# Expert weights in 16 KB pieces, biases on two row groups, scatter in float32r: one change to a decoder-block kernel

## Chip, core and metric

The kernel runs on one core of one Trainium2 chip. The metric is device time in microseconds (us), from one launch, for the whole program. TensorE (PE in the profile) multiplies into PSUM; VectorE (DVE), ScalarE (ACT) and GpSimd (POOL) do the elementwise work; SyncE's queue (SPq) issues the transfers from memory. "L976" is line 976 of the kernel.

## The reference, cut to what matters

One decoder block over 256 tokens of width 1024, all float32: three gated token mixers and then a mixture of experts.

```python
x = x + merged @ w_out                      # gated sum of three mixers (the front stage)
xt = rms_norm(x, g_ffn)                     # 256 tokens
logits = xt @ w_router + b_router           # 32 experts, top 4 per token, softmax over the 4
for each expert e and its tokens xb:
    hh = xb @ w_gate_up[e] + b_gate_up[e]   # 1024 -> 2048
    glu, lin = split(hh);  glu = min(glu, 7);  lin = clip(lin, -7, 7)
    act = glu * sigmoid(1.702 * glu) * (lin + 1)
    y = act @ w_down[e] + b_down[e]         # 1024 -> 1024
    x[tokens] += top_w * y
```

Each expert has 8 MB of `w_gate_up` and 4 MB of `w_down`; over 32 experts that is 403 MB, read once.

## The kernel before

**Front stage.** The first 277 us hold the mixers, the router and the choice of experts. Weights come in 2 MB chunks into two buffers; each is split into two float32r parts (high and low), which TensorE multiplies in three products of float32r matmuls (L793).

**Expert stage.** All 32 experts are computed in turn, each for up to 64 tokens ("slots"). The weights of an expert are six chunks of 2 MB: four of `w_gate_up` (256 rows of 2048 numbers) and two of `w_down` (512 rows of 1024 numbers). They go through a ring of nine buffers: SyncE issues chunk m when TensorE has released chunk m-9 (`ring_free`), and TensorE waits on `ring_full` of a buffer before it multiplies from it. In a chunk of `w_gate_up` partition p holds rows p and 128+p of the chunk's 256, each a piece of 8 KB in memory; in a chunk of `w_down` it holds rows p, 128+p, 256+p and 384+p, four pieces of 4 KB.

**One expert on TensorE** (`expert`, L1023 on), in program order:

1. `bias_mms` (L964): the expert's row of `b_gate_up` is put into the two PSUM banks `ps_gate` and `ps_up` as the first term of their sums. The row is chosen by `expert_row`, 32 partitions of 0 and 1, times `bgu_sb` on 32 partitions: 4 float32 matmuls of 512 columns.
2. Chunks 0 and 1 of `w_gate_up` (`up_mms`, L976), then `scatter_back` of tile 0 of the expert before (L1012): 0/1 matrix times `y_sb`, which returns the 64 slots to 128 token rows; then chunks 2 and 3.
3. `gather` for the next expert (L948, L959, L954), with `scatter_back` of tile 1 inside.
4. A wait for VectorE's last product `act_h` (L1415), four transposes of it (L984), a wait for ScalarE's copy into `hT_sb` (L521), and then the two chunks of `w_down` (`down_mms`, L992).

A float32 matmul stands as two MATMUL instructions in the trace. In pairs with 64 output columns each the two `half`s lie in different column groups of the array.

**Around it.** VectorE's loop (L1431) makes the one-hot matrix of the expert after next, adds scatter tile 0 to the tokens (`sum_up`, L1419), does the four steps of the activation (`swiglu`, L1411 to L1415), makes the next `expert_row` (`make_row`, L1339) and adds scatter tile 1. ScalarE copies `ps_y` to `y_sb`, takes the sigmoid and copies the transposes. Nothing schedules this but the written order and the semaphores.

**Before expert 0**, `h2` (the tokens after their norm, natural layout) is made half by VectorE (L1364) and half by GpSimd (L511, L514); the bias of expert 0 is issued in two parts, around the rank matmuls (L1081 to L1085) that place tokens into slots.

**After the last expert** TensorE scatters both tiles, VectorE adds them and SyncE writes the output.

## Time and profile before

| | us |
|---|---|
| median of 3 runs | 1223.77 (1223.08 to 1226.0) |
| span of the profiled execution | 1220.3 |
| front stage, to the first expert matmul | 276.9 |
| expert stage, to the last down matmul | 276.9 to 1211.8 |
| end of the program behind it | 8.5 |
| busy: PE | 1165.7 |
| busy: DVE | 354.3 |
| busy: ACT | 259.2 |
| busy: POOL | 38.4 |
| DMA moved | 447.58 MB in 89883 packets, mean 367 GB/s |

A program reads the trace of one execution. The span is what lies between the first and the last instruction of the core; the median of the timed runs is 3.5 us more than that span. Busy shares are averages over stages with different limits, so the stages have to be read apart. A busy TensorE in the trace can include the time in which pipelined matmuls drain.

### The profile page before, as it was taken

How to read it: one execution, taken by the hardware profiler on the slowest of the kernel's cores; microseconds unless marked ns; L12 is line 12 of the kernel's file. 1: busy time of each engine (PE TensorE's matmuls, PEld its weight loads, DVE VectorE, ACT ScalarE, POOL GpSimd, SP SyncE). 2: the span in 40 equal slices, each digit the busy share in tenths (PEclk: the TensorE clock that was granted, in tenths of full speed). 3: DMA queues.
4: the chain of work that ended last, by engine and by line, in shares of the span. 5: the costliest groups of instructions: out<-in, count | busy, mean ns of one | idle time of the engine just before them, and what ended most of it. 6: DMA issues, size and time to landing. Idle time of an engine off the chain costs nothing.

```text
span 1220.3 us, 13623 instructions
## 1 busy us (share of the span) xinstructions
PE 1165.7 (96%) x5385; PEld 507.9 (42%) x5385; DVE 354.3 (29%) x552; ACT 259.2 (21%) x450; POOL 38.4 (3%) x48
## 2 busy tenths in 40 slices
PE   7999999999999999999999999999999999999996
PEld 5887788863333333333333333333333333333332
DVE  4766655742111111122111222211111111111112
ACT  7556566431111111111111111111111111111110
POOL 1000230210000000000000000000000000000000
PEclk9999999979999999999999999999999999999999
DMA  8544336797999999999999999999999999999995
GB/s 315 207 172 173 138 138 220 280 405 286 410 416 417 418 417 417 417 417 417 418 417 418 417 417 418 418 417 417 418 417 417 418 417 417 417 417 417 418 417 240
DMA packets 89883, 447.58 MB, mean 367 GB/s; under 512 B 4774, under 2 KB 5316, under 8 KB 57060
## 3 DMA queue, kind: packets, MB, share of 16 engines
q1 hardware_dynamic: 89860, 447.26, 90.9%
q8 instruction: 16, 0.26, 0.1%
q14 instruction: 7, 0.06, 0.0%
HBM read 446.20 MB, written 1.05 MB: 367 GB/s over the span
## 4 chain that ended last, share of the span: by engine, by line
PE 74%; SPq 15%; DMA 5%; ACT 4%; DVE 1%; issue 1%; DVEq 0%
PE psum L976 28%; PE psum L793 16%; SPq L408 14%; PE psum L992 14%; DMA ring_b<-in_w_gate_up 5%; PE psum L1012 4%; PE psum L964 4%; PE psum L948 4%; ACT buffers L521 2%; PE psum L954 1%; PE psum L771 1%; PE psum L959 1%; ACT stage_r L521 1%; DVE stage_r L1199 0%; PE psum L940 0%
## 5 line engine op out<-in xcount | busy, mean ns | idle before, releaser
L976 PE MATMUL psum<-ring_b,buffers 128*64 128x512 f32 x1712 | 383.0, 596 | 6.9 <-DMA ring_b<-in_w_gate_up 6.4
L1419 DVE SCALAR_TENSOR_TENSOR x_sb<-psum,wgt,x_sb 128x1024 f32<-128x1024 f32 x64 | 82.1, 1283 | 547.0 <-PE psum L1012 547.0
L976 PEld LDWEIGHTS psum<-ring_b,buffers 128*64 128x64 f32 x1712 | 116.6, 137 | 266.7 <-issue 247.7
L793 PE MATMUL psum<-stage_r,model_r 128*128 128x512 f32 x672 | 162.5, 398 | 4.4 <-DVE stage_r L1199 2.4
L992 PE MATMUL psum<-ring_b,buffers 128*64 128x512 f32 x672 | 150.2, 594 | 7.4 <-ACT buffers L521 7.4
L793 PEld LDWEIGHTS psum<-stage_r,model_r 128*128 128x128 f32 x672 | 125.6, 190 | 32.9 <-issue 4.4
L715 ACT ACTIVATE buffers<-buffers 128x512 f32<-128x512 f32 x32 | 20.2, 630 | 553.0 <-DVE buffers L1411 553.0
L1199 DVE TENSOR_TENSOR stage_r<-ring_a,stage_r 128x1024 fp32r<-128x1024 f32 x72 | 90.3, 1274 | 49.1 <-ACT stage_r L521 49.1
L992 PE MATMUL psum<-ring_a,buffers 128*64 128x512 f32 x352 | 80.4, 598 | 16.9 <-ACT buffers L521 16.9
L992 PEld LDWEIGHTS psum<-ring_b,buffers 128*64 128x64 f32 x672 | 47.8, 137 | 99.6 <-issue 89.8
L521 ACT ACTIVATE stage_r<-ring_a 128x1024 fp32r<-128x1024 f32 x72 | 75.4, 1056 | 62.8 <-PE psum L793 56.4
L1411 DVE TENSOR_SCALAR buffers<-psum 128x512 f32<-128x512 f32 x32 | 22.1, 692 | 188.3 <-PE psum L976 188.3
L976 PE MATMUL psum<-ring_a,buffers 128*64 128x512 f32 x336 | 75.7, 592 | 0.0
L1012 PE MATMUL psum<-y,scatter 64*128 64x512 f32 x256 | 72.0, 640 | 0.7 <-ACT y L521 0.7
L521 ACT ACTIVATE y<-psum 128x512 f32<-128x512 f32 x32 | 19.1, 597 | 230.7 <-PE psum L992 230.7
L521 ACT ACTIVATE buffers<-psum 128x512 f32<-128x512 f32 x96 | 54.0, 595 | 58.3 <-PE psum L954 34.7
L964 PE MATMUL psum<-bgu,expert_row 32*64 32x512 f32 x256 | 63.8, 615 | 0.0
L948 PE MATMUL psum<-probs,onehot 128*64 128x512 f32 x256 | 62.2, 608 | 0.0
L793 PE MATMUL psum<-stage_r,y_r 128*128 128x512 f32 x240 | 55.3, 390 | 0.0
L793 PEld LDWEIGHTS psum<-stage_r,y_r 128*128 128x128 f32 x240 | 44.9, 188 | 9.5 <-DVE stage_r L1199 0.3
L992 PEld LDWEIGHTS psum<-ring_a,buffers 128*64 128x64 f32 x352 | 23.7, 136 | 59.5 <-issue 47.8
L976 PEld LDWEIGHTS psum<-ring_a,buffers 128*64 128x64 f32 x336 | 24.1, 137 | 48.0 <-issue 48.0
(169 smaller groups left out, 551.4 us busy)
## 6 DMA issues: line engine op xcount, KB each, us to landing
ring_b<-in_w_gate_up SPq DMA_DIRECT2D x107, 2048.0 KB, 25.0
ring_b<-in_w_down SPq DMA_DIRECT2D x42, 2048.0 KB, 28.4
ring_a<-in_w_down SPq DMA_DIRECT2D x22, 2048.0 KB, 28.0
ring_a<-in_w_gate_up SPq DMA_DIRECT2D x21, 2048.0 KB, 23.0
ring_a<-in_w_in SPq DMA_DIRECT2D x11, 2048.0 KB, 8.0
ring_a<-in_w_mem_kv SPq DMA_DIRECT2D x2, 2048.0 KB, 7.5
ring_a<-in_w_br_sgu SPq DMA_DIRECT2D x1, 2048.0 KB, 7.7
ring_b<-in_w_out SPq DMA_DIRECT2D x1, 2048.0 KB, 8.6
```

The source lines that it names most:

```text
L408: sp.dma_start(cube(buffer(b), c), src).then_inc(ring_full[b], 16)
L521: return nc.scalar.activation(dst, src, ACT.Copy, **kw)
L715: nc.scalar.activation(sig, glu, ACT.Sigmoid, scale=ALPHA).then_inc(sig_done, 1)
L793: last = mm(bank[:, 512 * t:512 * (t + 1)], lhsT[a][:, c0 + c, t * P:(t + 1) * P], stages[i % STAGES][b][:, c, :], start=(first and c == 0 ...
L948: last = mm(ps_x[SLOTS * half:SLOTS * (half + 1), :], onehot[:, t, 0:SLOTS], h2[:, t, 512 * half:512 * (half + 1)], start=(t == 0), stop=( ...
L964: mm(bank[SLOTS * half:SLOTS * (half + 1), :], expert_row, bgu_sb[:, col + 512 * half:col + 512 * (half + 1)], start=True, stop=False)
L976: last = mm(bank[SLOTS * half:SLOTS * (half + 1), :], xg[:, x_chunk(kc):x_chunk(kc) + SLOTS], w[:, c, col + 512 * half:col + 512 * (half + ...
L992: last = mm(ps_y[SLOTS * half:SLOTS * (half + 1), :], hT_sb[:, P * c + SLOTS * k:P * c + SLOTS * (k + 1)], w[:, c, 512 * half:512 * (half ...
L1012: last = mm(dst[:, 512 * half:512 * (half + 1)], scatter[r][rows_, t * P:(t + 1) * P], y_sb[rows_, :], start=True, stop=True)
L1199: v.tensor_tensor(lo, step_weights(i), hi.bitcast(F32), ALU.subtract).then_inc(lo_done, 1)
L1411: v.tensor_scalar(glu, ps_gate, LIMIT, None, ALU.min).then_inc(glu_done, 1)
L1419: v.scalar_tensor_tensor(x3[:, t, :], src, wgt[:, bass.ds(e + E * t, 1)], x3[:, t, :], ALU.mult, ALU.add).then_inc(summed, 1)
```

## The change

**Chunks.** The rows of an expert's matrices go to partitions in another order: of each 512 rows, partition p holds rows 4p to 4p+3. A chunk of `w_gate_up` takes two neighbouring rows of the four (16 KB in one piece), a chunk of `w_down` all four (16 KB). The sizes, the count and the order of chunks stay. The tokens and the activation are written in the matching order: VectorE and GpSimd write `h2` and `act_h` with a step of 128 elements between neighbours in a row of four (`by_chunks`), so that the transposes see the right 128 columns.

**Bias.** `b_gate_up` is split: its gate half on partitions 0 to 31, its up half on partitions 32 to 63, and `expert_row` covers 64 partitions, so that the matmuls into `ps_gate` and those into `ps_up` use different row groups. They are issued for the next expert right behind the transposes of `act_h`, ahead of the wait for ScalarE's copy. For this VectorE makes the row before `swiglu` and not after it.

**Scatter.** ScalarE's copies of `ps_y` and of the scatter matrix become float32r. VectorE computes the rest `y_lo = ps_y - y_hi`, and each scatter tile is four float32r matmuls (high and low part, two halves) in place of two float32 ones. Some small tiles move into the space of `gv_bc` and `wsT`, which the front stage has left by then.

```diff
-        bgu_sb, bdown_sb = bgu_all[0:E, :], bdown_all[0:E, :]
+        bdown_sb = bdown_all[0:E, :]
+        bgate_sb, bup_sb = bgu_all[0:E, 0:F], bgu_all[E:2 * E, 0:F]
...
-        y_sb = sb("y", 512)[:, :]
-        scat_sb = sb("scatter", TURN * SEQ)
+        y_hi, y_lo = (sb(n, 512, F32R)[:, :] for n in ("y_hi", "y_lo"))
+        scat_sb = sb("scatter", TURN * SEQ, F32R)
...
         def up_src(e, k):
-            return w_gate_up[0, e][k * 2 * P:(k + 1) * 2 * P, :].rearrange("(c p) n -> p c n", p=P)
+            half, c = k // 2, 2 * (k % 2)
+            rows_ = w_gate_up[0, e][half * 4 * P:(half + 1) * 4 * P, :].rearrange("(p c) n -> p c n", p=P)
+            return rows_[:, c:c + 2, :]
         def down_src(e, k):
-            return w_down[0, e][k * 4 * P:(k + 1) * 4 * P, :].rearrange("(c p) n -> p c n", p=P)
+            return w_down[0, e][k * 4 * P:(k + 1) * 4 * P, :].rearrange("(p c) n -> p (c n)", p=P)
+        def by_rows(ap):
+            return ap.rearrange("q (p c) -> q p c", p=P)
+        def by_chunks(ap):
+            return ap.rearrange("q (c p) -> q p c", p=P)
...
-                nc.gpsimd.tensor_tensor(h2[:, t, 512:D], h2[:, t, 512:D], gffn_bc[:, 512:D],
-                                        ALU.mult).then_inc(h2_pool, 1)
+                nc.gpsimd.tensor_tensor(by_chunks(h2[:, t, 512:D]), by_chunks(h2[:, t, 512:D]),
+                                        by_rows(gffn_bc[:, 512:D]), ALU.mult).then_inc(h2_pool, 1)
...
-            def bias_mms(bank, col):
+            def bias_mms():
                 for half in range(2):
-                    mm(bank[SLOTS * half:SLOTS * (half + 1), :], expert_row,
-                       bgu_sb[:, col + 512 * half:col + 512 * (half + 1)], start=True, stop=False)
+                    a = slice(512 * half, 512 * (half + 1))
+                    to = slice(SLOTS * half, SLOTS * (half + 1))
+                    mm(ps_gate[to, :], expert_row[0:E, :], bgate_sb[:, a], start=True, stop=False)
+                    mm(ps_up[to, :], expert_row[E:2 * E, :], bup_sb[:, a], start=True, stop=False)
...
             def scatter_mms(t, r, dst=ps_add):
-                for half in range(2):
-                    last = mm(dst[:, 512 * half:512 * (half + 1)], scatter[r][rows_, t * P:(t + 1) * P],
-                              y_sb[rows_, :], start=True, stop=True)
+                for part_ in (y_hi, y_lo):
+                    for half in range(2):
+                        last = mm(dst[:, 512 * half:512 * (half + 1)], scatter[r][rows_, t * P:(t + 1) * P],
+                                  part_[rows_, :], start=(part_ is y_hi), stop=(part_ is y_lo))
...
                 pe.wait_ge(xg_out, e + 1)
-                if not first:
-                    pe.wait_ge(row_done, e + 1)
-                    bias_mms(ps_gate, 0)
-                    bias_mms(ps_up, F)
                 for k in range(PER_EXPERT):
                     if k == UP_CHUNKS:
                         after()
                         pe.wait_ge(h_done, e + 1)
                         hidden_transposes().then_inc(hT_done, 1)
+                        if not last_one:
+                            pe.wait_ge(row_done, e + 2)
+                            bias_mms()
                         pe.wait_ge(hT_out, e + 1)
...
-                v.tensor_tensor(act_h, ps_up, sig, ALU.mult).then_inc(h_done, 1)
+                v.tensor_tensor(by_chunks(act_h), by_rows(ps_up), by_rows(sig), ALU.mult).then_inc(h_done, 1)
...
+            def y_low_part(e):
+                dve.wait_ge(y_out, e + 1)
+                v.tensor_tensor(y_lo, ps_y, y_hi.bitcast(F32), ALU.subtract).then_inc(y_low, 1)
...
             with dve.Fori(1, E - 1) as e:
                 make_onehot(e + 1)
+                y_low_part(e - 1)
                 sum_up(e - 1, 0)
+                make_row(e + 1)
                 swiglu(e)
-                make_row(e + 1)
                 sum_up(e - 1, 1)
```

The order of instructions shows it at two places. On SyncE's queue, where the expert stage begins, the six chunks of expert 0 stand so before (destination, source, and the shape: partitions, pieces, numbers per piece):

```order
L408 DMA ring_b<-in_w_gate_up 128x2x2048
L408 DMA ring_a<-in_w_gate_up 128x2x2048
L408 DMA ring_b<-in_w_gate_up 128x2x2048 x2
L408 DMA ring_a<-in_w_down 128x4x1024
L408 DMA ring_b<-in_w_down 128x4x1024
```

and so after:

```order
L420 DMA ring_b<-in_w_gate_up 128x4096
L420 DMA ring_a<-in_w_gate_up 128x4096
L420 DMA ring_b<-in_w_gate_up 128x4096 x2
L420 DMA ring_a<-in_w_down 128x4096
L420 DMA ring_b<-in_w_down 128x4096
```

The same chunks go to the same buffers in the same order, but a chunk's shape has lost its middle number: what was two or four pieces per partition is one.

On TensorE, inside the loop over experts, from the transposes of the next expert's tokens (L954) to that expert's first chunks, the order before is (L984 are the transposes of `act_h`, L992 the down matmuls, L964 the bias, L976 the up matmuls)

```order
L954 MATMUL psum<-ident,buffers 128x128 x4
L984 MATMUL psum<-ident,buffers 128x128 x4
L1037 REGISTER_ALU
L992 MATMUL psum<-ring_a,buffers 64x512 x8
L992 MATMUL psum<-ring_b,buffers 64x512 x8
L964 MATMUL psum<-bgu,expert_row 64x512 x4
L976 MATMUL psum<-ring_b,buffers 64x512 x8
L976 MATMUL psum<-ring_a,buffers 64x512 x8
```

and after (in the same sense L966, L998, then L978 and L979 for the bias, L1006 and L990):

```order
L966 MATMUL psum<-ident,buffers 128x128 x4
L998 MATMUL psum<-ident,buffers 128x128 x4
L978 MATMUL psum<-bgu,expert_row 64x512
L979 MATMUL psum<-bgu,expert_row 64x512
L978 MATMUL psum<-bgu,expert_row 64x512
L979 MATMUL psum<-bgu,expert_row 64x512
L1051 REGISTER_ALU
L1006 MATMUL psum<-ring_a,buffers 64x512 x8
L1006 MATMUL psum<-ring_b,buffers 64x512 x8
L990 MATMUL psum<-ring_b,buffers 64x512 x8
L990 MATMUL psum<-ring_a,buffers 64x512 x8
```

The bias has moved from behind the down matmuls to ahead of them, and the up matmuls of the next expert follow the down matmuls directly.

## Rows read from the trace of the kernel before

**Rows 1.** The page: busy time by engine, DMA share in 40 slices, costliest group.

```profile
PE 1165.7 (96%) x5385; PEld 507.9 (42%) x5385; DVE 354.3 (29%) x552; ACT 259.2 (21%) x450; POOL 38.4 (3%) x48
...
DMA  8544336797999999999999999999999999999995
...
L976 PE MATMUL psum<-ring_b,buffers 128*64 128x512 f32 x1712 | 383.0, 596 | 6.9 <-DMA ring_b<-in_w_gate_up 6.4
```

**Rows 2.** Stretches of the expert stage: length, busy per engine, PE clock, DMA share, GB/s.

```profile
360.00:960.00 600.00, 584.71 (x2696) 193.41 (x2692) 120.27 (x201) 64.33 (x121) 0.00 (x0) 1.00 1.02 417
960.00:1190.00 230.00, 218.51 (x1004) 71.58 (x1002) 45.92 (x77) 25.49 (x48) 0.00 (x0) 1.00 1.02 418
```

**Rows 3.** TensorE's waits at 920 to 1197 us: total us, times, longest.

```profile
PE psum L976 <- DMA ring_b<-in_w_gate_up: 6.4, 7, 1.0
```

**Rows 4.** Chain that ended last: start, us, what. Down matmuls, experts 0, 21, 31.

```profile
299.25 7.09 PE psum L992 x32
306.34 1.86 PE psum L964 x8
...
907.71 7.09 PE psum L992 x32
...
1204.69 7.11 PE psum L992 x32
```

**Rows 5.** The same chain, its DMA pieces and two issues four experts apart.

```profile
943.08 9.37 SPq L408
...
1063.66 9.38 SPq L408
...
1168.32 28.48 DMA ring_b<-in_w_gate_up
```

**Rows 6.** Stretches with w_gate_up chunks (17 us) and with w_down chunks (7 us).

```profile
1025.00:1042.00 17.00, 17.00 (x79) 5.25 (x77) 0.26 (x1) 0.60 (x1) 0.00 (x0) 1.00 1.01 421
1045.00:1052.00 7.00, 6.10 (x30) 2.10 (x30) 2.17 (x4) 1.15 (x3) 0.00 (x0) 1.00 1.03 410
1055.00:1072.00 17.00, 17.00 (x78) 5.19 (x76) 0.20 (x1) 0.60 (x1) 0.00 (x0) 1.00 1.02 423
```

**Rows 7.** A stretch of the front stage, inside a chunk with 2 KB pieces.

```profile
130.00:132.00 2.00, 2.00 (x11) 1.61 (x9) 2.00 (x4) 0.74 (x2) 0.71 (x1) 1.00 1.05 410
```

**Rows 8.** Stretches at the start of the expert stage.

```profile
277.00:280.00 3.00, 3.00 (x16) 1.00 (x18) 0.00 (x0) 1.42 (x2) 0.00 (x0) 1.00 0.00 0
300.00:306.00 6.00, 6.00 (x30) 1.87 (x26) 0.00 (x0) 0.00 (x0) 0.00 (x0) 1.00 0.74 269
```

**Rows 9.** Timeline of one turn in the expert stage.

```profile
528.18 1.13 PE L1012 MATMUL psum<-y,scatter 64*128 64x512 f32 x4
528.28 0.69 DVE L1415 TENSOR_TENSOR buffers<-psum,buffers 128x512 f32<-128x512 f32 x1
...
529.73 0.60 PE L984 MATMUL psum<-ident,buffers 128*128 128x128 f32 x4
...
531.07 7.09 PE L992 MATMUL psum<-ring_b,buffers 128*64 128x512 f32 x32 [0.74 <-ACT buffers L521]
```

**Rows 10.** The chain again: twelve float32r matmuls, then scatter tiles.

```profile
160.27 2.72 PE psum L793 x12
...
1142.25 1.06 PE psum L1012 x4
...
1212.48 1.15 PE psum L1012 x4
```

**Rows 11.** Timeline ahead of expert 0: start, us, engine, line, operation.

```profile
264.14 1.97 PE L964 MATMUL psum<-bgu,expert_row 32*64 32x512 f32 x4
...
267.73 1.64 POOL L514 TENSOR_TENSOR probs<-probs,gffn_bc 128x512 f32<-128x512 f32 x1
...
269.68 0.48 DVE L1379 TENSOR_SCALAR onehot<-iota,slot 128x128 f32<-128x128 f32 x2
...
271.21 3.68 PE L948 MATMUL psum<-probs,onehot 128*64 128x512 f32 x8
```

More of the change, by code:

```diff
@@ L710, in y_copy @@
                 act.wait_ge(ring_free, e * PER_EXPERT + PER_EXPERT)
-                copy(y_sb, ps_y).then_inc(y_out, 1)
+                copy(y_hi, ps_y).then_inc(y_out, 1)
             def sigmoid(e):
@@ L754, in _ @@
                         act.wait_ge(o_down, i + 2)
-                        copy(y_sb, ps_y).then_inc(o_y, 1)
+                        copy(y_hi, ps_y).then_inc(o_y, 1)
         @block.tensor
@@ L1021, in scatter_back, with expert @@
                 scatter_mms(t, r).then_inc(scattered, 1)
-            def expert(turn, r, between, after, first=False):
+            def expert(turn, r, between, after, last_one=False):
                 e = turn * TURN + r
                 pe.wait_ge(xg_out, e + 1)
-                if not first:
-                    pe.wait_ge(row_done, e + 1)
-                    bias_mms(ps_gate, 0)
-                    bias_mms(ps_up, F)
                 for k in range(PER_EXPERT):
@@ L1102, in after_first @@
                 gather(1)
-            expert(0, 0, lambda: bias_back(0), after_first, first=True)
+            expert(0, 0, lambda: bias_back(0), after_first)
             with pe.Fori(0, (E - 2) // TURN) as turn:
@@ L1338, in make_row @@
             def make_row(e):
-                v.tensor_scalar(expert_row, part[0:E, :], turn[0:E, 0:1], None, ALU.is_equal).then_inc(row_done, 1)
+                v.tensor_scalar(expert_row, part[0:2 * E, :], turn[0:2 * E, 0:1], None,
+                                ALU.is_equal).then_inc(row_done, 1)
                 dve.wait_ge(row_done, e + 1)
@@ L1343, in _ @@
             dve.wait_ge(pool_const, 9)
+            link(v.tensor_scalar(part[E:2 * E, :], part[E:2 * E, :], float(-E), None, ALU.add))
             make_row(0)
@@ L1478, in _ @@
                         dve.wait_ge(o_down, i + 1)
-                        v.tensor_scalar(expert_row, part[0:E, :], over[0:E, 1:2], None, ALU.is_equal).then_inc(o_row, 1)
+                        v.tensor_scalar(expert_row, part[0:2 * E, :], over[0:2 * E, 1:2], None,
+                                        ALU.is_equal).then_inc(o_row, 1)
                         v.tensor_scalar(over[:, 0:1], over[:, 0:1], 1.0, None, ALU.add)
@@ L1487, in _ @@
                         dve.wait_ge(o_sig, i + 1)
-                        v.tensor_tensor(act_h, ps_up, sig, ALU.mult).then_inc(o_h, 1)
+                        v.tensor_tensor(by_chunks(act_h), by_rows(ps_up), by_rows(sig), ALU.mult).then_inc(o_h, 1)
+                        dve.wait_ge(o_y, i + 1)
+                        v.tensor_tensor(y_lo, ps_y, y_hi.bitcast(F32), ALU.subtract).then_inc(o_ylow, 1)
                         for t in range(NT):
```

55 lines of the change are left out of this document (29 added, 26 removed).

## Prediction

> **What bounds the kernel now.** I read the page first. TensorE is busy for 1165.7 of 1220.3 us, and the DMA share is at its highest digit in nearly every slice of the expert stage [rows 1], so busy shares alone don't name a bound. The stretches of the expert stage come next: the 16 DMA engines stand at a share of 1.02 and at 417 to 418 GB/s from 360 us to 1190 us, with the granted clock at 1.00, the upper level [rows 2]. Then TensorE's waits: behind 920 us it waits 7 times for an up chunk, 6.4 us in sum [rows 3], and since the page gives the same 6.4 us for the whole trace [rows 1], not once before.
>
> Both are close to a bound, and two lines have to be compared. **TensorE's line:** the down matmuls of expert 0 begin at 299.25 and those of expert 21 at 907.71 [rows 4], so a free expert takes 608.46 / 21 = 28.97 us, and those of expert 31 would begin at 299.25 + 31 x 28.97 = 1197.3. They begin at 1204.7, 7.4 us later. **DMA's line:** two issues 24 chunks apart, at 943.08 and 1063.66 [rows 5], give 5.024 us a chunk, 30.14 us an expert. It is the slower line from the start; only the nine chunks in the ring hide that until they are used up, near 930 us. The chain ends with the last up chunk, which lands at 1196.8 [rows 5]. So DMA sets the end, but TensorE's line stands only 7.4 us before it: faster transfers alone would give at most 7.4 us, a shorter TensorE turn alone nothing. The change does both.
>
> **Chunks of 16 KB pieces.** Where chunks of w_gate_up (8 KB pieces) are moved the rate is 421 to 423 GB/s, where those of w_down (4 KB) are moved it is 410 [rows 6]; over eight such stretches the means are 421.5 and 410.5. A chunk of 2.097 MB then takes 4.975 or 5.109 us; four and two of them make 30.12 us, which agrees with the 30.14 above. Each of 16 engines moves 16 pieces of an up chunk and 32 of a down chunk, so 0.134 us / 16 = 8.4 ns go to each piece. With 16 KB it is 8 pieces: 4.975 - 8 x 0.0084 = 4.908 us, 427 GB/s, 29.45 us an expert. Such a piece doesn't occur before; bounds are these. Above: a piece costs nothing more once it is 8 KB, 4.975 us. Below: the whole cost per piece goes, 4.975 - 0.134 = 4.841 us. For the value between them I go by the rows of the stream itself. One row speaks for less: in the front stage a chunk with 2 KB pieces runs at 410 GB/s [rows 7], where 8.4 ns a piece would allow 390. That is a burst of 2 us and not a steady stream, so I give it weight in a rival and not in the value.
>
> From the ring's first refill that isn't waited for (chunk 13, near 303 us) to the last up chunk there are 177 chunks, 119 up and 58 down: 119 x (4.975 - 4.908) + 58 x (5.109 - 4.908) = 8.0 + 11.7 = **19.6 us less** on DMA's line. The refills before it stay tied to TensorE: DMA stands idle at 277 to 280 us, when all nine buffers are full, and again around 303 us [rows 8]; faster chunks only lengthen these pauses.
>
> **TensorE's line** now has to come down by at least (19.6 - 7.4) / 31 = 0.39 us an expert, to 28.58, or it takes the end over. The bias leaves its place of 1.86 us behind the down matmuls [rows 4]. It now lies behind the transposes, where TensorE waits 0.74 us for ScalarE's copy [rows 9]. If the two row groups run together on top of the two column groups it takes 0.93 us there, else 1.86: it adds 0.1 to 1.1 us. A scatter tile takes 1.06 us now; four float32r matmuls at 0.23 us each (2.72 us for 12 [rows 10]) take 0.46 us if the halves run together, as the float32 ones do, or 0.91: two tiles give back 0.3 to 1.2 us. The step behind h_done: act_h is ready at 528.97, its transposes start at 529.73 [rows 9]. This slack of 0.76 shrinks by the scatter's gain (0.15 to 0.6), and the strided write can double the 0.69 us of L1415, so at worst 0.5 us comes out. In sum 28.97 - 1.86 + (0.1 to 1.1) - (0.3 to 1.2) = 26.0 to 27.9, at worst 28.4 us. That is under 28.58 and under 29.45 at every end, so DMA's line decides, now from the first experts on, and TensorE waits for it about 2 to 3 us in each. The new VectorE step (y_lo, 0.69 us like L1415, which also reads PSUM and SBUF [rows 9]) and its wait for ScalarE's copy hide behind two chunks of up matmuls, 7 us; queued behind that wait are sum_up, make_row and swiglu, which are wanted later still. Without that cover each would cost 0.7 us an expert. make_row falls in VectorE's idle time. SyncE issues one more small transfer, at 189 us, with nothing waiting for it.
>
> **Before expert 0** each us counts in full, since DMA stands still for TensorE's first release. The gather starts at 271.21, right behind the second half of the bias, which takes 1.97 us like the first; the one-hot matrix is there at 270.16 and GpSimd's part of h2 at 269.37 [rows 11]. With both halves ahead of the rank matmuls the gather can start 0.1 us behind the one-hot matrix: 0.95 us gained. Against it, GpSimd's and VectorE's writes with a step: if GpSimd's four operations, some 6.2 us by the one of 1.64, took twice as long, the gather would start at 275.6, 4.4 us later. No row has such an access; I take 0 and keep both ends.
> GpSimd's second operation also reads with the step. The Trainium skill ("GPSIMD Engine Reference", section "Performance pitfalls for Q7 kernels") puts a read with steps over 8 bytes at some 50% more per element, for programs on its cores; on the two L514 operations that would be an estimated 1.6 us, and the gather at 271.0, where it stands now. No run here shows it yet.
>
> **Behind the last up chunk:** VectorE's y_lo comes in, 0.75 us with its handoff; the first scatter tile, 1.15 us now [rows 10], takes 0.15 to 0.6 us less; act_h may cost up to 0.7 more. That is +0.1 to +1.3 us; I take 0.4. The last down chunk lands two chunks, 9.8 us, behind the last up chunk and is wanted 11.4 us behind it (half of the 7.11 us from 1204.69 [rows 4]), so it stays hidden.
>
> **Sum:** -19.6 + 0 + 0.4 = -19.2 us against the profiled execution: a span of 1201.1. The median of the runs stands 3.5 us above that span, so 1223.8 - 19.2 = **1204.6 us**. About 0.3% (3.7 us) is what a measurement of this kernel can tell from no change.
>
> **The rivals.**
> *Only 4 KB pieces were dear.* If an 8 KB piece already runs at the full rate, as the 2 KB ones make thinkable [rows 7], only the down chunks gain: 58 x 0.134 = 7.8 us, 1216.4 us. Chance 0.13.
> The Trainium skill ("DMA: Bandwidth & Descriptors", section "Why small descriptors are slow (HBM only)") names a fixed cost of 3 cycles per packet, where 32 bytes move in a cycle. By it 4 KB pieces are 1.1% dearer than 8 KB ones, and the trace shows 2.7% [rows 6]; an estimate by it gives a gain of 8.5 us, 1215.7.
> *The whole cost per piece goes.* 119 x 0.134 + 58 x 0.268 = 31.5 us, 1192.7. For it: nothing but the bound. TensorE at up to 28.4 would then take part of it back. Chance 0.10.
> *TensorE's line doesn't move* (neither bias nor scatter gets shorter, or act_h and the bias come out in full): it ends the program 7.4 us before today, 1216.4 to 1217. It decides above 28.58 us an expert, which the ends above don't reach. Chance 0.03.
> *The pieces aren't what paces the stream.* The two rates of rows 6 differ for another reason, such as the distance in memory between rows, or a long piece is cut up again behind the queue: 5.02 us a chunk as before, 1221 to 1225. Chance 0.08.
> *Long pieces are slower.* Partitions now read at addresses 32 KB apart, in runs of 16 KB, where they read 8 KB side by side; if 16 engines then meet in the same part of memory, the chunk gets slower. The place is the stream from 303 us on, the point from which it decides 5.02 us a chunk. At the rate of today's down chunks for all of them it costs 119 x 0.134 = 15.9 us, 1240. Against it: the front stage reads rows 24 KB apart and still reaches 410 GB/s [rows 7]. Chance 0.07.
>
> **Chances and range.** Forecast 0.59 (4.86 to 4.95 us a chunk, 1197 to 1212), the rivals 0.13, 0.10, 0.03, 0.08 and 0.07. Faster by over 0.3%: 0.59 + 0.13 + 0.10 + 0.03 = 0.85; within 0.3%: 0.08; slower: 0.07. The range has to take in the 1216.4 of the dear 4 KB pieces with up to 2 us from the start and tail, and reaches down to the whole cost per piece: 1192 to 1219.
>
> **What would show it.** Stretches in the middle of the expert stage should all read about 427 GB/s, with no dip for down chunks; the page's packets should fall from 89883 by 40960 (65536 pieces become 24576). TensorE's waits for DMA should stand in every expert, 2 to 3 us each, in place of 6.4 us in all, and the granted clock should stay at 1.00 beside them; if it fell to 0.50 in a turn, 3 us of slack would have to cover it. The free turn, without these waits, should be 26 to 28 us. The forecast is wrong if the rate stays at 417 to 421, if waits for DMA are missing, or if the first up matmul starts over 2 us from 276.9.

## Result, and the profile after

The changed kernel takes **1203.38 us** (median of 4 runs, 1202.39 to 1204.85), the kernel before 1223.42 beside it: a ratio of 0.9821, 95% interval 0.9804 to 0.9839, 20 us less. The profiled execution took 1202.39 us with a span of 1200.6; the span before was 1220.3. The forecast was 1204.6, with a span of 1201.1. The span came out 0.5 us below the forecast; the rest of the 1.2 us is that the median stands only 2.8 us above the profiled span, where the forecast took 3.5.

The page of the changed kernel, the lines that answer to [rows 1]: busy time, DMA share and GB/s by slice, packets, the costliest group, and one DMA issue (count, size, median us from issue to landing).

```profile
PE 1121.7 (93%) x5385; PEld 500.0 (42%) x5385; DVE 385.0 (32%) x585; ACT 261.8 (22%) x450; POOL 39.8 (3%) x48
...
DMA  9545246697999999999999999999999999999995
GB/s 320 200 154 208 77 162 234 243 397 308 385 427 427 428 428 430 430 428 428 429 428 428 428 428 428 428 428 428 428 428 428 430 428 428 430 430 428 428 428 227
DMA packets 48971, 447.58 MB, mean 373 GB/s; under 512 B 4790, under 2 KB 5332, under 8 KB 24372
...
L990 PE MATMUL psum<-ring_b,buffers 128*64 128x512 f32 x1712 | 386.3, 596 | 43.5 <-DMA ring_b<-in_w_gate_up 43.1
...
ring_b<-in_w_gate_up SPq DMA_DIRECT2D x107, 2048.0 KB, 38.0
```

From 330 us on, all slices but the last stand at 427 to 430 GB/s; [rows 2] had 417 and 418. The packets fell from 89883 to 48971, by 40912 (40960 were forecast), so a 16 KB piece is not cut up again on its way. The up matmuls (L990, before L976) take the same 596 ns each, but now wait 43.1 us for DMA there, where they waited 6.4. With 7.8 us at the chunks in `ring_a` its waits for chunks come to 50.9 us. So the bound is DMA, as before, and it has become faster.

Stretches of the expert stage, to be held against [rows 2] and [rows 6] (length, busy per engine, PE clock, DMA share, GB/s):

```profile
360.00:960.00 600.00, 568.14 (x2756) 191.05 (x2754) 144.44 (x232) 69.11 (x127) 0.00 (x0) 1.00 1.01 428
1025.00:1042.00 17.00, 15.76 (x80) 5.42 (x80) 5.57 (x10) 2.67 (x5) 0.00 (x0) 1.00 1.01 428
1045.00:1052.00 7.00, 6.44 (x32) 1.97 (x30) 0.69 (x1) 0.60 (x1) 0.00 (x0) 1.00 1.01 431
1055.00:1072.00 17.00, 15.76 (x82) 5.44 (x80) 4.94 (x10) 2.66 (x5) 0.00 (x0) 1.00 1.01 428
```

The dip to 410 for down chunks has gone. From 551 us on, the chain that ended last passes through one transfer in every second expert; the first, the second and the last of eleven pieces, with what follows the last one (start, us, what):

```profile
547.78 3.46 PE psum L990 x16
...
551.39 37.82 DMA ring_b<-in_w_gate_up
...
608.45 39.50 DMA ring_b<-in_w_gate_up
...
1137.04 39.48 DMA ring_b<-in_w_gate_up
1176.56 3.68 PE psum L990 x16
1180.26 0.69 DVE buffers L1426
...
1182.33 1.04 DVE buffers L1430
...
1184.76 7.11 PE psum L1006 x32
...
1192.53 0.70 DVE y_lo L1443
1193.27 0.75 PE psum L1027 x4
```

Two things are read there. From 608.45 to 1137.04 are nine steps of twelve chunks: 528.59 / 108 = **4.894 us a chunk**, 29.37 us an expert. And the first of these transfers is issued only at 551.39: from the first expert up to there the chain consists almost wholly of TensorE's own work. TensorE's first wait for a chunk comes a little later, at 558.9; the first in the changed kernel, then the first in the kernel before:

```profile
559.88 3.65 PE L990 MATMUL psum<-ring_b,buffers 128*64 128x512 f32 x16 [0.99 <-DMA ring_b<-in_w_gate_up]
```

```profile
1015.92 3.65 PE L976 MATMUL psum<-ring_b,buffers 128*64 128x512 f32 x16 [0.68 <-DMA ring_b<-in_w_gate_up]
```

One turn of TensorE in which it waits for no transfer, from the timeline (the down matmuls of two neighbouring experts start at 302.35 and 328.83; two more starts, at 355.33 and 381.81, give 26.48 us too):

```profile
301.33 0.64 PE L978 MATMUL psum<-bgu,expert_row 32*64 32x512 f32 x1
301.34 0.64 PE L979 MATMUL psum<-bgu,expert_row 32*64 32x512 f32 x1
301.35 0.64 PE L978 MATMUL psum<-bgu,expert_row 32*64 32x512 f32 x1
301.35 0.64 PE L979 MATMUL psum<-bgu,expert_row 32*64 32x512 f32 x1
301.81 0.59 PE L978 MATMUL psum<-bgu,expert_row 32*64 32x512 f32 x1
...
302.35 3.65 PE L1006 MATMUL psum<-ring_a,buffers 128*64 128x512 f32 x16
...
316.23 0.50 PE L1027 MATMUL psum<-y_hi,scatter 64*128 64x512 f32 x2
316.57 0.40 PE L1027 MATMUL psum<-y_lo,scatter 64*128 64x512 f32 x2
...
326.10 1.08 DVE L1430 TENSOR_TENSOR buffers<-psum,buffers 128x512 f32<-128x512 f32 x1
```

The four bias matmuls run side by side: all four start within 0.02 us, and both passes of all are over in about 1.05 us, where they took 1.86 [rows 4]. A scatter tile takes some 0.7 us in place of 1.06. The strided product of the activation (L1430) takes 1.08 us in place of 0.69 [rows 9].

**The account of the spans** (1220.3 to 1200.6, -19.7): the first up matmul starts at 279.82 in place of 276.94, +2.9. From there the last up chunk lands after 896.7 us in place of 919.9 (1176.52 in place of 1196.80), -23.2. Behind it the end comes after 24.1 us in place of 23.5, +0.6.

### The profile page after: what moved, and what is told of

Read it like the earlier page. It is cut to its first block, busy times and chain, and to the rows that moved or that the text cites. A ratio compares the mean times of both kernels' runs of the same rounds, so it can differ in the third digit from the quotient of the medians.

```text
span 1200.6 us, 13647 instructions
## 1 busy us (share of the span) xinstructions
PE 1121.7 (93%) x5385; PEld 500.0 (42%) x5385; DVE 385.0 (32%) x585; ACT 261.8 (22%) x450; POOL 39.8 (3%) x48
## 2 busy tenths in 40 slices
DMA packets 48971, 447.58 MB, mean 373 GB/s; under 512 B 4790, under 2 KB 5332, under 8 KB 24372
## 3 DMA queue, kind: packets, MB, share of 16 engines
HBM read 446.20 MB, written 1.05 MB: 373 GB/s over the span
## 4 chain that ended last, share of the span: by engine, by line
PE 58%; DMA 36%; ACT 2%; DVE 1%; issue 1%; POOL 0%; SPq 0%; POOLq 0%; DVEq 0%
DMA ring_b<-in_w_gate_up 36%; PE psum L990 18%; PE psum L805 16%; PE psum L1006 12%; PE psum L960 3%; PE psum L978 2%; PE psum L1027 2%; PE psum L966 1%; PE psum L998 1%; PE psum L783 1%; PE psum L971 1%; ACT stage_r L533 1%; DVE stage_r L1212 0%; ACT probs L645 0%; POOL probs L523 0%
## 5 line engine op out<-in xcount | busy, mean ns | idle before, releaser
L990 PE MATMUL psum<-ring_b,buffers 128*64 128x512 f32 x1712 | 386.3, 596 | 43.5 <-DMA ring_b<-in_w_gate_up 43.1
L990 PEld LDWEIGHTS psum<-ring_b,buffers 128*64 128x64 f32 x1712 | 117.4, 137 | 291.9 <-issue 212.5
L805 PE MATMUL psum<-stage_r,model_r 128*128 128x512 f32 x672 | 165.3, 403 | 4.4 <-DVE stage_r L1212 2.4
L1006 PE MATMUL psum<-ring_b,buffers 128*64 128x512 f32 x672 | 150.1, 594 | 0.0
L1443 DVE TENSOR_TENSOR y_lo<-psum,y_hi 128x512 fp32r<-128x512 f32 x32 | 22.1, 691 | 255.9 <-ACT y_hi L533 255.9
L1006 PEld LDWEIGHTS psum<-ring_b,buffers 128*64 128x64 f32 x672 | 47.4, 137 | 98.3 <-issue 90.2
L990 PE MATMUL psum<-ring_a,buffers 128*64 128x512 f32 x336 | 76.4, 596 | 7.8 <-DMA ring_a<-in_w_gate_up 7.8
L1006 PE MATMUL psum<-ring_a,buffers 128*64 128x512 f32 x352 | 80.4, 598 | 0.7 <-ACT buffers L533 0.7
L533 ACT ACTIVATE y_hi<-psum 128x512 fp32r<-128x512 f32 x32 | 19.1, 597 | 238.0 <-PE psum L1006 238.0
L960 PE MATMUL psum<-probs,gv_bc 128*64 128x512 f32 x256 | 62.2, 607 | 1.2 <-POOL probs L526 1.2
L990 PEld LDWEIGHTS psum<-ring_a,buffers 128*64 128x64 f32 x336 | 22.9, 137 | 60.1 <-issue 40.0
L1006 PEld LDWEIGHTS psum<-ring_a,buffers 128*64 128x64 f32 x352 | 23.3, 136 | 55.7 <-issue 45.8
L979 PE MATMUL psum<-bgu,expert_row 32*64 32x512 f32 x128 | 35.5, 627 | 0.0
```

Of the source, the lines that this page charges most:

```text
L533: return nc.scalar.activation(dst, src, ACT.Copy, **kw)
L805: last = mm(bank[:, 512 * t:512 * (t + 1)], lhsT[a][:, c0 + c, t * P:(t + 1) * P], stages[i % STAGES][b][:, c, :], start=(first and c == 0 ...
L960: last = mm(ps_x[SLOTS * half:SLOTS * (half + 1), :], onehot[:, t, 0:SLOTS], h2[:, t, 512 * half:512 * (half + 1)], start=(t == 0), stop=( ...
L979: mm(ps_up[to, :], expert_row[E:2 * E, :], bup_sb[:, a], start=True, stop=False)
L990: last = mm(bank[SLOTS * half:SLOTS * (half + 1), :], xg[:, x_chunk(kc):x_chunk(kc) + SLOTS], w[:, c, col + 512 * half:col + 512 * (half + ...
L1006: last = mm(ps_y[SLOTS * half:SLOTS * (half + 1), :], hT_sb[:, P * c + SLOTS * k:P * c + SLOTS * (k + 1)], w[:, c, 512 * half:512 * (half ...
```

## The experiments

Two questions stood: whether two lines (TensorE's and DMA's) set the end as the prediction has it, and whether it is the length of a piece that makes DMA's line.

**1. The pieces alone.** The kernel before with the new chunk layout and the writes of `h2` and `act_h` that go with it; bias and scatter as before. The main lines, against the kernel before (the other diffs are against the changed one):

```diff
-            return w_down[0, e][k * 4 * P:(k + 1) * 4 * P, :].rearrange("(c p) n -> p c n", p=P)
+            return w_down[0, e][k * 4 * P:(k + 1) * 4 * P, :].rearrange("(p c) n -> p (c n)", p=P)
...
-                v.tensor_tensor(act_h, ps_up, sig, ALU.mult).then_inc(h_done, 1)
+                v.tensor_tensor(by_chunks(act_h), by_rows(ps_up), by_rows(sig), ALU.mult).then_inc(h_done, 1)
```

> The kernel before, with the 16 KB pieces and the matching writes of h2 and act_h alone; bias and scatter as before. Two-lines theory: DMA's line gets 20 us shorter (31 x 0.6 and the rest of 177 chunks), but TensorE's line stood only 7.4 us ahead of the old end, so it takes the end over: 1223.4 - 7.4 = 1216 us, up to 1219 where the strided product of the activation (0.35 us longer) pushes the transposes. TensorE then hardly waits for DMA after the first experts, and a free turn is 28.9 to 29.3 us, against DMA's 29.4, so both lines run side by side; the wait for a buffer comes back on the DMA side. Rival, DMA's line alone was the bound and TensorE had room: the whole gain, 1203 to 1204 us.

Measured: 1216.93 us, 1224.59 for the kernel before beside it; ratio 0.9942 (0.9926 to 0.9957), 7.7 us less. The middle of the expert stage, TensorE's group of up matmuls on the page, and two pieces of the chain:

```profile
360.00:960.00 600.00, 584.71 (x2694) 193.42 (x2692) 125.71 (x201) 64.31 (x121) 0.00 (x0) 1.00 1.01 428
```

```profile
L988 PE MATMUL psum<-ring_b,buffers 128*64 128x512 f32 x1712 | 381.5, 596 | 0.5 <-ACT buffers L533 0.5
```

```profile
1168.02 7.09 PE psum L1004 x32
1175.10 1.86 PE psum L976 x8
...
1196.85 9.82 PE psum L1004 x32
```

The stream runs at the full 428 GB/s, TensorE waits for no chunk at all, and the chain holds no transfer in the expert stage. The down matmuls of expert 0 start at 298.78, those of expert 31 at 1196.85: 28.97 us an expert, the turn of [rows 4] to the hundredth. The prediction's TensorE line would have had them at 1197.3. The time agrees with that line, but the interval (5.3 to 9.1 us less) doesn't fix the 7.4 to a tenth, and the last 32 matmuls of this profile take 9.82 us where the kernel before has 7.11 (see run 11 for why). One part of my expectation was loose: nothing comes back as a wait of DMA's, since 29.37 us an expert is still slower than 28.97. TensorE just never uses up what lies in the ring: it gains only 31 x 0.4 = 12 us on DMA, and the stock is worth some 28 (below).

**2. The engines' part alone.** The changed kernel with the chunks and the writes laid out as before; bias and scatter stay changed.

```diff
-            return w_down[0, e][k * 4 * P:(k + 1) * 4 * P, :].rearrange("(p c) n -> p (c n)", p=P)
+            return w_down[0, e][k * 4 * P:(k + 1) * 4 * P, :].rearrange("(c p) n -> p c n", p=P)
```

> The changed kernel with the chunks laid out as before (8 KB and 4 KB pieces, h2 and act_h written in rows); bias on two row groups behind the transposes and float32r scatter stay. Two-lines theory: DMA's line is what it was, 30.1 us an expert, and TensorE's turn (26.5 us) only waits more: 1223 to 1225 us, no change against the kernel before; TensorE's waits for DMA add up to about 31 x (30.1 - 26.1) less the 36 us of the filled ring, some 80 to 90 us, in place of 6.4. Rival, TensorE's busy share of 96% is the bound: each turn 2.5 us shorter, 31 x 2.5 = 77 us less, at least below 1200.

Measured: 1223.86 us, ratio 0.9990 (0.9978 to 1.0002): no change. TensorE is busy for 44 us less than before and waits for DMA instead:

```profile
PE psum L988 <- DMA ring_b<-in_w_gate_up: 56.5, 55, 1.4
PE psum L988 <- DMA ring_a<-in_w_gate_up: 18.3, 15, 1.2
```

The sum is 74.8 us, a little below the 80 to 90 expected. So the pieces alone bring 7.7 us, the engines alone none that can be measured, both together 20. Some 12 us exist only together. That is what two lines 7.4 us apart give, and what no sum of single effects gives.

**3. The bias as before**, in its old place behind the down matmuls, on one row group; VectorE makes the row behind `swiglu` again.

```diff
-                    mm(ps_gate[to, :], expert_row[0:E, :], bgate_sb[:, a], start=True, stop=False)
-                    mm(ps_up[to, :], expert_row[E:2 * E, :], bup_sb[:, a], start=True, stop=False)
+                    mm(bank[SLOTS * half:SLOTS * (half + 1), :], expert_row[0:E, :],
+                       bgu_sb[:, col + 512 * half:col + 512 * (half + 1)], start=True, stop=False)
...
-                        if not last_one:
-                            pe.wait_ge(row_done, e + 2)
-                            bias_mms()
```

> The changed kernel with the bias as it was: one row group (32 partitions), four matmul pairs in a row, behind the down matmuls. Theory: the free turn of TensorE grows from 26.5 by 1.86 less what the four-way bias costs in its new place (0 to 0.3), to about 28.0 us; that is still below DMA's 29.4, so the time stays at 1203 to 1204 us, and TensorE's 51 us of waits for DMA shrink to some 5 to 10. Rival, the place of the bias is part of the gain: 31 x 1.5 = 46 us of TensorE's time come out in part, 1210 or more.

Measured: 1203.40 us, ratio 0.9827 (0.9811 to 0.9842), the same as the changed kernel. The down matmuls start at 356.53 and 384.77, a turn of 28.24 us, and the waits shrink from 50.9 us to

```profile
PE psum L988 <- DMA ring_b<-in_w_gate_up: 5.3, 6, 0.9
```

**4. The scatter as before**, in float32 and without `y_lo`.

```diff
-                for part_ in (y_hi, y_lo):
-                    for half in range(2):
-                        last = mm(dst[:, 512 * half:512 * (half + 1)], scatter[r][rows_, t * P:(t + 1) * P],
-                                  part_[rows_, :], start=(part_ is y_hi), stop=(part_ is y_lo))
+                for half in range(2):
+                    last = mm(dst[:, 512 * half:512 * (half + 1)], scatter[r][rows_, t * P:(t + 1) * P],
+                              y_hi[rows_, :], start=True, stop=True)
```

> The changed kernel with the scatter in float32 as before (no y_lo, one copy). Theory: two tiles at 1.06 in place of 0.66 us make the free turn 27.3 us, below DMA's 29.4: the expert stage keeps its length, TensorE's waits for DMA fall from 51 to about 26 us. Behind the last chunk y_lo (0.75 us with handoff) goes and the tile is 0.45 us longer: -0.3. In sum 1203 us, within 0.1% of the changed kernel. Rival, scatter paces the stage: 25 us more, 1228.

Measured: 1201.82 us, ratio 0.9815 (0.9802 to 0.9828), whose interval overlaps that of the changed kernel. The turn is 27.14 us (354.41 to 381.55), the waits for chunks 32.1 us (26 expected). Either of the two edits on TensorE would have done alone. Put beside each other, with TensorE's line = first down matmuls + 31 free turns:

| kernel | free turn | TensorE's line, expert 31 | its down matmuls start | median |
|---|---|---|---|---|
| before | 28.97 | 1197.3 | 1204.7 (DMA) | 1223.4 to 1226.2 |
| pieces only | 28.97 | 1196.9 | 1196.9 (TensorE) | 1216.9 |
| bias as before | 28.24 | 1175.4 | 1183.3 (DMA) | 1203.4 |
| scatter as before | 27.14 | 1141.5 | 1182.6 (DMA) | 1201.8 |
| changed | 26.48 | 1123.2 | 1184.8 (DMA) | 1203.4 |

(Where TensorE decides, its line is the measured start; the medians of before are those measured beside the others.) The point at which TensorE takes over lies between 28.24 and 28.97 us; the prediction had 28.58, which these runs bracket but don't pin down.

**5. Only the down chunks in 16 KB pieces**, up chunks and `h2` as before.

```diff
-            half, c = k // 2, 2 * (k % 2)
-            rows_ = w_gate_up[0, e][half * 4 * P:(half + 1) * 4 * P, :].rearrange("(p c) n -> p c n", p=P)
-            return rows_[:, c:c + 2, :]
+            return w_gate_up[0, e][k * 2 * P:(k + 1) * 2 * P, :].rearrange("(c p) n -> p c n", p=P)
```

> The changed kernel with w_gate_up's chunks (and h2) laid out as before, 8 KB pieces; w_down's stay at 16 KB. A fixed 8.4 ns a piece gives 4.975 us for each of 119 up chunks and 4.90 for each of 58 down chunks: 119 x 0.075 = 9 us more than the changed kernel, 1212 us, and the stretches with up chunks read 421 GB/s, those with down chunks 428. Rival, the gain is made by the down chunks alone: 1203 to 1204.

Measured: 1212.24 us, ratio 0.9887 (0.9868 to 0.9906): the 1212 of a cost per piece. So the step from 8 to 16 KB in the up chunks is worth about 9 us. The short stretches do not read as expected: those of 17 us, where I looked for 421, read 427 to 430, and those of 7 us, where I looked for 428, 419 to 421. Which chunk moves when has shifted against the kernel before (35.6 us lie here between issue and landing of an up chunk, 25.0 there), so I read nothing from them. The whole stage reads 424 GB/s, between 422 and 428.

**6. All chunks in 8 KB pieces**: the up chunks as in the run above, and

```diff
-            return w_down[0, e][k * 4 * P:(k + 1) * 4 * P, :].rearrange("(p c) n -> p (c n)", p=P)
+            return w_down[0, e][k * 4 * P:(k + 1) * 4 * P, :].rearrange("(h p c) n -> p h (c n)", p=P, h=2)
```

> The changed kernel with 8 KB pieces in all chunks (up chunks as before, down chunks two neighbouring rows per partition, twice). Fixed cost per piece: 4.975 us a chunk throughout, 177 x (4.975 - 4.90) = 13 us more than the changed kernel, 1216 to 1217 us; all stretches read 421 GB/s. Rival, only the shortest pieces are dear and the rest is the order of rows: below 1210.

Measured: 1215.64 us, ratio 0.9928 (0.9911 to 0.9945). All its runs (1213.99 to 1218.46) lie above the rival's 1210.

**7 and 8. The length alone.** In the runs so far the order of the rows in memory changes together with the length. Here each chunk moves exactly the changed kernel's bytes to the same places, in two DMAs: in one kernel each takes alternate 4 KB quarters of a partition's 16 KB (shown), in the other one contiguous half (with a and b exchanged on the left of the pattern).

```diff
-                sp.dma_start(in_chunk(b, k), src).then_inc(ring_full[b], 16)
+                for h in range(2):
+                    sp.dma_start(piece(in_chunk(b, k), h), piece(src, h)).then_inc(ring_full[b], 16)
...
+        def piece(ap, h):
+            return ap.rearrange("p (a b n) -> p b a n", a=2, b=2)[:, h]
```

> The changed kernel; every chunk fills the same bytes of SBUF from the same 16 KB of memory per partition, but as two DMAs that take alternate 4 KB quarters. If the length of a piece sets the rate, each chunk takes what a down chunk took before, 5.11 us: 177 x 0.21 = 37 us more than the changed kernel, 1240 us, 410 GB/s. Rival, the order and distance of the rows in memory made the gain and the length doesn't matter: 1203 to 1206.

> The same two DMAs per chunk, but each takes one contiguous 8 KB half of a partition's 16 KB. If the length sets the rate: 4.975 us a chunk, 13 us more than the changed kernel, 1216 to 1217 us, 421 GB/s, as with 8 KB pieces in one DMA. If a DMA has a cost of its own, it comes on top here and in the run with 4 KB quarters alike, so that the difference of the two is that of the length: 177 x 0.134 = 24 us. Rival, rows and not length: 1203 to 1206, and no difference to the quarters.

Measured: **1244.53 us** with quarters (ratio 1.0153, 1.0134 to 1.0172, slower than before) and **1215.87 us** with halves (0.9925, 0.9907 to 0.9944). The stretch from 360 to 960 us, first with quarters:

```profile
360.00:960.00 600.00, 543.45 (x2626) 181.38 (x2622) 137.57 (x221) 65.88 (x121) 0.00 (x0) 1.00 1.03 410
```

then with halves:

```profile
360.00:960.00 600.00, 558.75 (x2710) 187.56 (x2708) 143.74 (x231) 68.00 (x126) 0.00 (x0) 1.00 1.01 422
```

and the run with 8 KB pieces in one DMA:

```profile
360.00:960.00 600.00, 559.27 (x2712) 187.74 (x2710) 143.22 (x230) 68.14 (x125) 0.00 (x0) 1.00 1.01 422
```

Same addresses, same bytes, and 28.7 us between 4 KB and 8 KB. The quarters and halves also differ in the order in which a partition's bytes are read, but that is not what costs: 8 KB pieces give the same 422 GB/s in two orders of rows, and 4 KB pieces the same 410 here and for the down chunks of [rows 6]. Two DMAs in place of one cost nothing that can be measured: 1215.87 and 1215.64. With the rates of a whole stage, 410, 422 and 428 GB/s, a chunk of 2.097 MB takes 5.115, 4.970 and 4.900 us (4.894 by the chain): 16 pieces fewer per engine save 0.145 us, 8 fewer again save 0.070 to 0.076, that is 9.1 and 8.8 to 9.5 ns a piece. TensorE's turns tell it more finely. Once it waits for chunks, its down matmuls start every 30.72 us with quarters, 29.82 with halves and with 8 KB in one DMA, 29.67 with only the down chunks in 16 KB, and 29.37 in the changed kernel. Six chunks a turn, that is 5.120, 4.971, 4.945 and 4.894 us a chunk: **9.3 ns a piece from 4 to 8 KB and 9.6 ns from 8 to 16 KB**, and the mixed kernel lies where four chunks of 4.971 and two of 4.894 put it. The cost per piece is constant over this range. The quarters came out 4 us above the 1240 expected, mostly because 5.120 - 4.894 is more than the 0.21 us a chunk that I reckoned with.

**9 and 10. The step moved into the transposes.** Writing `h2` and `act_h` with a step costs time on VectorE and GpSimd. Here they write rows as before and TensorE's transposes read every fourth column; in the second kernel the scatter is float32 as well.

```diff
+        def strided(ap, c):
+            return ap.rearrange("q (p c) -> q c p", p=P)[:, c, :]
...
-                    last = nc.tensor.transpose(ps_x[:, P * c:P * (c + 1)], xn[:, P * c:P * (c + 1)], ident[:, :])
+                    last = nc.tensor.transpose(ps_x[:, P * c:P * (c + 1)], strided(xn, c), ident[:, :])
...
-                    last = nc.tensor.transpose(ps_hT[:, P * c:P * (c + 1)], act_h[:, P * c:P * (c + 1)],
+                    last = nc.tensor.transpose(ps_hT[:, P * c:P * (c + 1)], strided(act_h, c),
                                                ident[:, :])
```

> The changed kernel, but h2 and act_h are written in rows as before, and the step of four lies in what TensorE's eight transposes per expert read. Theory: GpSimd and VectorE are back at 1.6 and 0.7 us, which takes 0.7 us out ahead of expert 0 and 0.35 behind the last chunk: 1 us less, 1202 to 1203, less than a measurement tells. If TensorE reads with the step at full rate its free turn is 26.1; if such a transpose takes four times as long (0.3 to 1.2 us for four), the turn is 28.3 and the time still 1203 to 1205, since DMA's line of 29.4 stays the bound. Rival, strided reads cost the turn over 2.1 us and TensorE takes the end over: 1210 or more.

> The same with the scatter in float32 as before, so that y_lo with its 0.75 us goes behind the last chunk. Theory: another 0.3 us less at the end, 1202; the free turn is 27.0 us. The best that these parts give; a front stage that runs without dips of the clock would show as 2 to 3 us less in any of these runs alike. Rival, a turn above 28.6 us: TensorE decides, 1205 or more.

Measured: 1201.63 us (0.9810, 0.9793 to 0.9827) and 1202.88 us (0.9818, 0.9800 to 0.9835); the changed kernel beside them 1203.88 (0.9812, 0.9792 to 0.9832). None of the three can be told from another. The trace of the first shows the local effect: the free turn is 26.49 us, and the product of the activation (L1433 there) is back at 0.69 us:

```profile
375.97 0.69 DVE L1433 TENSOR_TENSOR buffers<-psum,buffers 128x512 f32<-128x512 f32 x1
...
376.54 0.75 PE L969 MATMUL psum<-ident,buffers 128*128 128x128 f32 x4
...
377.00 0.57 PEld L1001 LDWEIGHTS psum<-ident,buffers 128*128 128x128 f32 x4
377.12 0.64 PE L1001 MATMUL psum<-ident,buffers 128*128 128x128 f32 x4
```

The same place in the changed kernel:

```profile
380.21 0.42 PEld L998 LDWEIGHTS psum<-ident,buffers 128*128 128x128 f32 x4 [0.15 <-DVE buffers L1430]
```

The expected turn of 26.1 didn't come, for two reasons. Most of the 0.39 us that the strided product takes more is hidden behind the scatter tile and the tokens' transposes; only 0.15 us show as a wait. And the transposes that read with the step pay about as much again: their weight loads take 0.56 and 0.57 us for four, where rows as before take 0.42 and 0.47. The kernel with neither step (run 2) has a free turn of 26.35 us, 0.13 less than these two. With the scatter in float32 the turn is 27.28 (27.0 expected) against the 27.14 of run 4. So the step costs about 0.13 us a turn in either place. I found no version that beats the changed kernel measurably.

**11. The changed kernel once more.**

> The changed kernel itself beside the last two. Theory: 1203 to 1204 us; the profiled execution's front stage ends anywhere between 276.5 and 280 us as in the other runs, the rest of the span is the same within 0.5 us: 920.8 us from the first up matmul to the end. Rival, the 2.9 us that its front stage had over the kernel before belong to the change: it starts at 279 to 280 again.

Measured: 1203.88 us. Its profiled execution has a span of 1203.2, and the first up matmul starts at 279.77, as in the first profile and as the rival had it; more on that below. The expectation of the same rest within 0.5 us missed: 923.4 us in place of 920.8. The chain shows where:

```profile
1185.09 9.37 PE psum L1006 x32
```

and the stretches around it (1180 to 1188 us; the PE clock stands before the last two numbers):

```profile
1180.00:1183.00 3.00, 0.74 (x6) 0.30 (x4) 2.80 (x4) 0.63 (x1) 0.00 (x0) 0.97 1.00 426
1183.00:1185.00 2.00, 1.12 (x4) 0.72 (x4) 1.33 (x2) 0.57 (x1) 0.00 (x0) 0.50 0.51 213
1185.00:1188.00 3.00, 2.92 (x8) 1.00 (x10) 0.00 (x0) 0.03 (x1) 0.00 (x0) 0.50 0.01 5
```

TensorE is busy for 0.74 of 3 us, and then its granted clock is 0.50, the lower level of 1.2 GHz, from 1183 to 1188 us. The last down matmuls take 9.37 us where they took 7.11. The first profile has the same idle time there (0.88 of 3 us busy) and a clock of 1.00 throughout. So this differs from one execution to another of the same kernel.

## Why the prediction was right, and where it wasn't

**Two lines, 7.4 us apart.** Shown. Pieces alone gave 7.7 us, 5.3 to 9.1 by the interval (7.4 from the lines), the engines alone nothing that can be measured, and the table above has the crossing on both sides of where it was worked out. The kernel of the rival in which TensorE's line doesn't move is that of run 1: 1216.4 to 1217 forecast for it, 1216.9 measured. One number in this step was wrong: the prediction has the ring used up near 930 us in the kernel before, but TensorE first waits for a chunk there at 1015.2.

**The cost per piece.** Shown, by the two kernels that move the same bytes to the same places and differ in the length. The term was slightly too small: 8.4 ns were read from [rows 6], 9.3 to 9.6 were measured, 4.894 us a chunk in place of 4.908. Over 177 chunks the stream gained 177 x (5.024 - 4.894) = 23.0 us, and 23.2 are in the account, in place of 19.6. Of the difference 2.5 us are the faster chunk and 0.9 that the mean of [rows 6], 5.019, was below the 5.024 of [rows 5]. The rival of a vanishing cost (433 GB/s, 1192.7) and that of 4 KB pieces alone being dear (1216.4) both fell: the step from 8 to 16 KB counts at the same rate. The rivals in which pieces are not what paces, or long ones are slower, fell with the quarters and halves.
The Trainium skill ("DMA: Bandwidth & Descriptors", section "Why small descriptors are slow (HBM only)") gives 3 cycles for a packet, where a cycle moves 32 bytes. An estimate by it makes the quarters 1.2% slower than the halves (the prediction has 1.1%); the stretches show 422 against 410, 2.9%. The measurement decides: the fixed part here is two to three times that, and the 1215.7 us that the prediction worked out by it for the change is 12 us above what was measured.

**TensorE's turn.** 26.0 to 27.9 forecast, 26.48 found. The bias took the cheap one of its two ends, 1.05 us for all four. The start of the transposes to the start of the down matmuls went from 1.34 us (529.73 to 531.07 [rows 9]) to 1.60 (327.23 to 328.83), so the bias costs 0.3 us in its new place, inside 0.1 to 1.1. The strided product took 0.39 us more, and 0.13 of it came out (at worst 0.5 was forecast): with rows written and read as before the turn is 26.35.

**"From the first experts on, TensorE waits 2 to 3 us in each."** This step failed. TensorE waits in 64 places for 50.9 us in sum, but the first wait comes at 558.9 us; from there on it is 2.4 us an expert (50.9 over the 21 experts up to the last up chunk), against the 29.37 - 26.48 = 2.9 that the lines leave. I had forgotten here what the same text says of the kernel before: the ring holds a stock, and TensorE gains only 2.9 us on DMA in a turn, so that it needs (558.9 - 302.4) / 26.48 = 9.7 turns for it, 28.0 us in all. No time hangs on it, since DMA's line runs from 303 us on either way. The other traces give the same stock. With the scatter as before TensorE gains 2.23 us a turn and first waits at 644.5, after 12.7 turns: 28 us. With the bias as before it is 1.13 us and 1027.0, 25.7 turns: 29 us. In the kernel before it is 1.17 us and 1015.2, 24.7 turns: 29 us.

**Before expert 0.** Taken as 0 with ends of -0.95 and +4.4; the first up matmul starts 2.88 us later. TensorE's first matmuls of the router logits already start 2.86 us later (260.03 in place of 257.17), ahead of all that was changed there. One place where it arises, in the chain of the changed kernel:

```profile
127.52 4.61 PE psum L805 x12
```

Ahead of them TensorE is busy for 11.29 of 14.5 us, and from 127.5 to 132 us its granted clock is 0.62. In the kernel before it is busy for 11.08 of 14.3 us at this place, but the clock stays at 1.00 and the same twelve matmuls stand with 3.01 us. The dip takes 1.6 us; another 1.2 lie ahead of it (the twelve start at 127.52 in place of 126.30). Five of the thirteen profiled executions have the dip (both of the changed kernel, the engines' part alone, only the down chunks in 16 KB, and the quarters); the other eight do not.
The prediction named a first up matmul over 2 us from 276.9 as a sign that it is wrong, and by this sign its step "before expert 0" missed in both profiles of the changed kernel (279.82 and 279.77). The runs speak against the change as the cause: the kernel with halves computes and orders everything on the four compute engines as the changed kernel does, and it has no dip and starts its first up matmul at 276.84. The kernels with the bias or the scatter as before start it at 277.68 and 277.59. Since the changed kernel itself was late in both of its profiles, a link with its code isn't excluded; I leave that open.
What is the change's: GpSimd's four operations grew and the gather now waits for them,

```profile
266.00 2.01 POOL L523 TENSOR_SCALAR probs<-x_sb,rstd 128x512 f32<-128x512 f32 x1 [36.79 <-DVE rstd L1348]
...
271.69 1.94 POOL L526 TENSOR_TENSOR probs<-probs,gffn_bc 128x512 f32<-128x512 f32 x1
...
274.11 3.68 PE L960 MATMUL psum<-probs,gv_bc 128*64 128x512 f32 x8 [1.23 <-POOL probs L526]
```

The runs price both ends. From the logits to the first up matmul it is 19.77 us before and 19.79 in the changed kernel; with rows written as before (engines only, and step in the transposes) 19.05 and 19.26, with the step but the bias as before (pieces only) 20.10. So the step costs 0.3 to 0.7 us and the order of the bias gives back as much: 0 was right for what the change does, because two terms cancelled that the prediction had left between -0.95 and +4.4.
The rule of the Trainium skill ("GPSIMD Engine Reference", section "Performance pitfalls for Q7 kernels") of some 50% more for a read with steps over 8 bytes: the operation that reads and writes with the step takes 1.52 and 1.94 us against 1.26 and 1.64 in the kernel before, about 20% more, and the one that only writes with it 2.01 against 1.62. The trace decides: an estimate by the page would be too high here.

**Behind the last up chunk.** +0.4 forecast, +0.6 found in the first profile: `y_lo` comes in with 0.74 including its handoff, the tile takes 0.75 in place of 1.15, the product 1.04 in place of 0.69. Where the clock falls there, as in run 11, it is some 2.6 us more.

So 1204.6 was closer than its terms, and that was luck: the stream gained 3.6 us more than forecast, and 2.9 us at the start, which the kernel with halves does not have, took most of that back.

## What to carry to other kernels

Where two engines are both near a bound, work out where each one's line alone would end, and how much stock lies between them, before adding up gains: one part worth 8 us and one worth nothing gave 20 together, because each alone ran into the other's line. A stream from memory at full rate still pays a fixed cost per contiguous piece, here 9.3 to 9.6 ns on each of 16 engines, so going from 4 to 8 to 16 KB per partition gave 410, 422 and 428 GB/s; the order of rows is free to choose if the tokens are permuted to match. Once the slower line is known, check which edits on the other are still needed: here one of two would have done.

## What the runs showed that I had not expected

- SyncE's issues. Before, issuing a chunk held its queue for 9.37 us at times [rows 5]; with one piece per partition each takes 0.33 us:

```profile
369.46 0.33 SPq L420 DMA_DIRECT2D ring_a<-in_w_down  x1
```

  With 8 KB pieces in one DMA the chain shows mostly 4.4 us. What holds the issue wasn't tested. The time didn't depend on it: two shorter issues per chunk (halves) and one long one gave the same.
- Four transposes on TensorE that read every fourth float32 column pay some 0.1 us for it in their weight loads (0.56 and 0.57 us against 0.42 and 0.47), where VectorE's write with that step costs 0.39 us more on 0.69, and GpSimd's some 20 to 25%.
- Behind the last chunk TensorE's clock falls in most executions and not in all. The last 32 matmuls take 8.5 to 9.8 us in ten of the thirteen profiled executions and 7.11 in three: both profiles of the first comparison and the one with the scatter as before. Two profiles of one kernel can so differ by 2.6 us with nothing changed, as much as the smaller terms of the sum, and that the two profiles compared first are alike in this is luck.
